# Rotary halves swapped by transfers, and selection rounds in other steps, in a fused two-block network

**Profile.** One profiled execution on the slowest core, in us unless ns is written; L12 is line 12 of the kernel. 1 busy time (PEld: TensorE's weight loads), 2 busy tenths in 40 slices (PEclk: granted clock), 3 DMA queues, 4 the chain that ended last, 5 costly groups with the idle time before them and its releaser, 6 DMA issues.

```text
span 3314.7 us, 46323 instructions
## 1 busy us (share of the span) xinstructions
PE 3274.5 (99%) x17114; PEld 2768.3 (84%) x17114; DVE 2293.3 (69%) x3656; ACT 1549.1 (47%) x2484; POOL 253.2 (8%) x302
## 2 busy tenths in 40 slices
PE   8999999999999999999999999999999999999998
PEld 6878888888998889878887898889887788878897
DVE  5777876568777767678755677467656976567574
ACT  4455434445544444345744444344434565444343
POOL 1000000000000000028200000000000670000000
PEclk9999999999999999999999999999999999999999
DMA  4333332333333333322222333333332232223332
GB/s 147 90 89 89 105 103 83 102 105 102 102 102 89 99 98 100 96 82 89 90 89 64 94 98 101 92 105 99 97 100 85 87 102 77 77 77 99 105 100 78
DMA packets 424781, 314.06 MB, mean 95 GB/s; under 512 B 15432, under 2 KB 421376, under 8 KB 424592
## 3 DMA queue, kind: packets, MB, share of 16 engines
q1 hardware_dynamic: 421264, 301.77, 30.4%
q0 software_dynamic: 2896, 8.49, 0.8%
q10 hardware_dynamic: 432, 1.31, 0.1%
HBM read 309.40 MB, written 2.13 MB: 94 GB/s over the span
## 4 chain that ended last, share of the span: by engine, by line
PE 95%; DVE 3%; ACT 1%; issue 1%; DMA 0%; DVEq 0%; SPq 0%; ACTq 0%
PE G L814 66%; PE B L863 7%; PE G L863 6%; PE G L1079 2%; PE G L1032 1%; PE G L1056 1%; PE G L1209 1%; PE B L803 1%; PE B L697 1%; PE B L725 1%; PE G L748 1%; PE B L1079 1%; DVE w_lo L2415 1%; PE G L1098 1%; PE G L803 1%
## 5 line engine op out<-in xcount | busy, mean ns | idle before, releaser
L1503 ACT ACTIVATE w_hi<-raw 128x1024 fp32r<-128x1024 f32 x421 | 445.7, 1059 | 841.3 <-PE G L814 774.0
L2415 DVE TENSOR_TENSOR w_lo<-raw,w_hi 128x1024 fp32r<-128x1024 f32 x422 | 522.8, 1239 | 421.0 <-ACT w_hi L1503 412.1
L814 PE MATMUL G<-y_hi,w_hi 128*128 128x512 f32 x1824 | 720.0, 395 | 1.5 <-DVE w_lo L2415 1.4
L814 PE MATMUL G<-y_hi,w_lo 128*128 128x512 f32 x1824 | 711.0, 390 | 0.0
L814 PE MATMUL G<-y_lo,w_hi 128*128 128x512 f32 x1824 | 710.7, 390 | 0.0
L814 PE MATMUL G<-xn_hi,w_hi 128*128 128x512 f32 x1504 | 590.4, 393 | 3.4 <-DVE w_lo L2415 3.4
L814 PE MATMUL G<-xn_hi,w_lo 128*128 128x512 f32 x1504 | 585.7, 389 | 0.0
L814 PE MATMUL G<-xn_lo,w_hi 128*128 128x512 f32 x1504 | 585.3, 389 | 0.0
L814 PEld LDWEIGHTS G<-y_hi,w_hi 128*128 128x128 f32 x1824 | 342.8, 188 | 81.9 <-issue 10.0
L814 PEld LDWEIGHTS G<-y_lo,w_hi 128*128 128x128 f32 x1824 | 342.8, 188 | 73.4 <-issue 3.6
L814 PEld LDWEIGHTS G<-y_hi,w_lo 128*128 128x128 f32 x1824 | 342.8, 188 | 71.8
(11 more groups left out here) (575 smaller groups left out, 5892.1 us busy)
## 6 DMA issues: line engine op xcount, KB each, us to landing
raw<-in_w_in SPq DMA_DIRECT2D x128, 512.0 KB, 4.4
raw<-in_ffn_w_gate SPq DMA_DIRECT2D x88, 512.0 KB, 4.0
raw<-in_ffn_w_up SPq DMA_DIRECT2D x88, 512.0 KB, 5.2
raw<-in_ffn_w_down SPq DMA_DIRECT2D x64, 512.0 KB, 4.0
raw<-in_w_mlp_up SPq DMA_DIRECT2D x32, 512.0 KB, 4.5
raw<-in_w_mlp_down SPq DMA_DIRECT2D x32, 512.0 KB, 3.9
raw<-in_xa_wkv SPq DMA_DIRECT2D x32, 512.0 KB, 4.3
raw<-in_w_out SPq DMA_DIRECT2D x24, 512.0 KB, 3.9
```

Of the source, the lines that this page charges most:

```text
L814: m = pe.matmul(bank[:, 0:n], a[:, k, kt, :], b[:, kt * S:kt * S + n], start=(kt == tiles[0] and t == 0), stop=(kt == tiles[-1] and t == 2))
L1503: act.activation(weights_part(w_hi, n + 1, k), raw_part(n + 1, k), ACT.Copy).then_inc(s_whi, 1)
L2415: dve.tensor_tensor(weights_part(w_lo, n + 1, k), raw_part(n + 1, k), weights_part(w_hi, n + 1, k).bitcast(F32), ALU.subtract).then_inc(s_ ...
```

**Timings so far.**

- median of 3 runs: 3312.47 us
- profiled execution, own time: 3316.53 us
- its span: 3314.7 us
- TensorE busy: 3274.5 us (99%)
- VectorE busy: 2293.3 us (69%)
- ScalarE busy: 1549.1 us (47%)
- GpSimd busy: 253.2 us (8%)
- granted TensorE clock, mean: 0.997

**Reference program.**

```python
for l in range(2):
    x = x + 0.5 * swiglu(...)
    h = rms_norm(x, mix_norm[l])
    (a_val, a_gate, b_gate, c_gate, b_h, q, k, v, q_idx, k_idx, w_idx) = split(h @ w_in[l])
    y_a = conformer_conv(a_val, a_gate, ...)        # 31 taps
    y_b = short_gated_conv(b_gate, c_gate, b_h, ...) # 3 taps
    q, k, q_idx, k_idx = (apply_rope(t, cos, sin) for t in (q, k, q_idx, k_idx))
    y_c = dsa_attention(q, k, v, q_idx, k_idx, w_idx)  # each query keeps its 128 best keys by index score
    x = x + concatenate([y_a, y_b, y_c]) @ w_out[l]
    x = x + memory_cross_attention(...)
    x = x + 0.5 * swiglu(...)

def apply_rope(t, cos, sin):      # heads of 64
    t1, t2 = t[..., :32], t[..., 32:]
    return concatenate([t1 * cos - t2 * sin, t2 * cos + t1 * sin])
```

**Patch.** For index query, query and key tiles the product with `rot` is left out. ScalarE, after the evacuation of such a tile, issues four transfers of 32 partitions each that write the tile with its halves swapped into one of two buffers; before that it waits for its own evacuation and, for query and key tiles, for VectorE's rotation of the tile that used the buffer before (two tiles back). The sign is in the sine table. In a step, VectorE rotates before it sums the index scores. Rounds of selection are distributed anew: for the third block (2), seven steps from 18 to 24 have one round each where three steps from 18 to 20 had two; for the last block (3), two rounds stand in step 25 and 14 in the attention, where seven stood in steps 21 to 25 and nine in the attention.

```diff
-        rope_part = at(17 * T, T)
+        rope_parts = [at(19 * T, T), at(17 * T, T)]
+        key_rope_part = at(20 * T, T)
...
-        selections |= {p: (2, range(*r)) for p, r in {12: (0, 3), 13: (3, 4), 14: (4, 7), 15: (7, 10)}.items()}
-        selections |= {p: (2, range(2 * p - 26, 2 * p - 24)) for p in range(18, 21)}
-        selections |= {p: (3, range(*r)) for p, r in {21: (0, 1), 22: (1, 2), 23: (2, 3), 24: (3, 5), 25: (5, 7)}.items()}
+        selections |= {p: (2, range(*r)) for p, r in {12: (0, 4), 13: (4, 6), 14: (6, 7), 15: (7, 9)}.items()}
+        selections |= {p: (2, range(p - 9, p - 8)) for p in range(18, 25)}
+        selections |= {25: (3, range(0, 2))}
...
-        last_selection = {i: n for n, i in enumerate((1, 5, 7, 9, 11, 13, 15, 17, 19), 7)}
+        last_selection = {i: n for n, i in enumerate((-2, 0, 1, 3, 4, 5, 7, 8, 9, 11, 13, 15, 17, 19), 2)}
...
+        swaps = [(l, key) for l in range(2) for key in [("qi", 0), ("qi", 1)] + [(x, t) for x in "qk" for t in range(4)]]
+
+        def swapped(l, key):
+
+            parity = key[1] % 2
+            return s_swap[parity], 64 * (1 + [x for x in swaps if x[1][1] % 2 == parity].index((l, key)))
...
             def rotate(l, key, among=None):
 
                 kind_, t = key
+                if kind_ != "ki":
+                    return
...
-                pe.matmul(bank[:, :], rot, rope_tile(key), start=True, stop=True)\
...
                         ins = act.activation(dst, G[2 * (n % 2) + k][:, :], ACT.Copy)
                         if k == 1:
                             ins.then_inc(s_free, 1)
+                            act.wait_ge(s_free, n + 1)
+                        else:
+                            ins.then_inc(rope_a.sem, rope_a.mark(l, *key))
+                            act.wait_ge(rope_a.sem, rope_a.at(l, *key))
+                        before = swaps.index((l, key))
+                        if key[0] != "qi":
+                            act.wait_ge(rope_v.sem, rope_v.at("tile", l, *swaps[before - 2][1]))
+                        for o in range(0, P, 32):
+                            act.dma_start(rope_parts[k][o:o + 32, :], dst[o + 32 - o % 64 * 2:o + 64 - o % 64 * 2, :]).then_inc(s_swap[k], 16)
...
-        def rope(dve, link, l, key, part):
-
-            x = rope_tile(key)
-            dve.wait_ge(full.sem, full.at("rot", l, *key))
-            dve.tensor_tensor(part, B[BANK.get(("rot", l) + key, 0)][:, :], sincos_r[:, 1, :], ALU.mult)\
-               .then_inc(rope_v.sem, rope_v.mark("rot", l, *key))
-            plain = B[BANK.get(("twice", l), 0)][:, :] if key[0] == "ki" else x
+        def rope(dve, link, l, key):
+
+            x, part = rope_tile(key), key_rope_part if key[0] == "ki" else rope_parts[key[1] % 2]
+            if key[0] == "ki":
+                dve.wait_ge(full.sem, full.at("rot", l, *key))
+                plain, other = B[BANK.get(("twice", l), 0)][:, :], B[BANK.get(("rot", l) + key, 0)][:, :]
+            else:
+                dve.wait_ge(*swapped(l, key))
+                plain, other = x, part
+            dve.tensor_tensor(part, other, sincos_r[:, 1, :], ALU.mult).then_inc(rope_v.sem, rope_v.mark("rot", l, *key))
             link(dve.tensor_tensor(x, plain, sincos_r[:, 0, :], ALU.mult))
             dve.tensor_tensor(x, x, part, ALU.add).then_inc(rope_v.sem, rope_v.mark("tile", l, *key))
...
+                    for key in rotations.get(p, ()):
+                        rope(dve, link, l, key)
                     if p in index_heads:
                         index_scores(dve, link, l, *index_heads[p])
-                    for key in rotations.get(p, ()):
-                        rope(dve, link, l, key, rope_part)
```

More of the change, by code:

```diff
@@ L199, in build_program @@
         h = sb("h", [P, KT * S])
-        consts = sb("consts", [P, 4 * P + 1])
+        consts = sb("consts", [P, 4 * P + 2])
         ones_r = sb("ones_r", [P, P], F32R)
@@ L203, in build_program @@
         ones = ones_r[:, :].bitcast(F32)
-        inv_freq = consts[:, 4 * P:4 * P + 1]
+        inv_freq, swap_sign = consts[:, 4 * P:4 * P + 1], consts[:, 4 * P + 1:4 * P + 2]
         par = sb("par", [P, 4 * P])
@@ L265, in build_program @@
         trig_v, trig_a = signal("s_angles"), signal("s_sines")
-        rope_v = signal("s_rope")
+        rope_v, rope_a = signal("s_rope"), signal("s_rope_tile_evacuated")
+        s_swap = [sem("s_even_tile_swapped"), sem("s_odd_tile_swapped")]
         conv_v, conv_a, conv_p = signal("s_conv_vector"), signal("s_conv_act"), signal("s_conv_pool")
@@ L1181, in rotate @@
                 kind_, t = key
+                if kind_ != "ki":
+                    return
                 pe.wait_ge(s_free, P0[{"qi": "qidx", "ki": "kidx"}.get(kind_, kind_) + str(l)] + t // 2 + 1)
                 bank = take(("rot", l) + key, (rope_v, ("rot", l) + key), among)
[L1184 to L1191, removed]
-                pe.matmul(bank[:, :], rot, rope_tile(key), start=True, stop=True)\
+                twice = take(("twice", l), (rope_v, ("tile", l, "ki", 0)))
+                pe.wait_ge(dsa_a.sem, dsa_a.at("twofold", l))
+                pe.wait_ge(s_free, P0[f"kidx{l}"] + 1)
+                pe.matmul(bank[:, :], twofold[:, 1, :], kw[0:64, :], start=True, stop=True)
+                pe.matmul(twice[:, :], twofold[:, 0, :], kw[0:64, :], start=True, stop=True)\
                   .then_inc(full.sem, full.mark("rot", l, *key))
@@ L2059, in _ @@
                         dst = cut(qi if name == "qidx" else qkv, 2 * i + k + (4 if name == "k" else 0))
+                        key = ({"qidx": "qi"}.get(name, name), 2 * i + k)
                         ins = act.activation(dst, G[2 * (n % 2) + k][:, :], ACT.Copy)
@@ L2069, in _ @@
                         act.wait_ge(rope_v.sem, rope_v.at("rstd_tok", l))
+                        if i == 0:
+                            act.wait_ge(rope_v.sem, rope_v.at("tile", l, "k", 2))
                         for b in range(NB):
@@ L3271, in _ @@
                         dve.wait_ge(rope_v.sem, rope_v.at("rstd", l))
-                        for c in range(2):
-                            ins = dve.tensor_tensor(sincos_r[:, c, :], sincos[:, c, :], rstd[:, :], ALU.mult)
+                        dve.scalar_tensor_tensor(sincos_r[:, 1, :], sincos[:, 1, :], swap_sign, rstd[:, :], ALU.mult, ALU.mult)
+                        ins = dve.tensor_tensor(sincos_r[:, 0, :], sincos[:, 0, :], rstd[:, :], ALU.mult)
                         link(ins)
@@ L3419, in constants @@
         if m % 64 < 32:
-            rot[m + 32, m] = -1.0
+            rot[m + 32, m] = 1.0
         else:
@@ L3424, in constants @@
     freq = np.float32(10000.0) ** (-np.arange(0, 64, 2, dtype=np.float32) / np.float32(64))
-    return np.concatenate([ident, causal, rot, qcausal, np.tile(freq, 4)[:, None].astype(np.float32)], axis=1)
+    return np.concatenate([ident, causal, rot, qcausal, np.tile(freq, 4)[:, None].astype(np.float32),
+                           np.where(i % 64 < 32, -1.0, 1.0)[:, None].astype(np.float32)], axis=1)
 NAMES = ["x", "norm_mix_g", "w_in", "b_gate", "gmlp_ln_g", "gmlp_ln_b", "gmlp_w_s", "gmlp_b_s", "lru_conv_w", "lru_conv_b",
```

**Predicted.** TensorE was taken to set the pace; per layer 16 to 17 us of new waiting against 9.1 us saved lost 7 us, taken as 4 to 5 us for fewer selection rounds, giving 3322 us, range 3303 to 3337 us.

**Effect.** Slower: a run takes 1.6% more time than it did.

The changed kernel takes 3364.85 us (median of 6 runs, 3363.06 to 3368.78) against 3312.36 us (median of 6 runs, 3311.33 to 3316.22) for the kernel before: a ratio of 1.0158, with a 95% interval of 1.0148 to 1.0169. It is 52 us slower. The profiled execution took 3368.78 us, its span is 3367.0 us. First the head and two parts of the page of the changed kernel: busy time by engine, and the chain of waits that ended last.

A forecast was written before the change was run, and what follows sets the result against it.

The forecast's parts named there:

- The direction (slower), and the chain of wait, issues, tap products and split: Six late steps of each layer: ScalarE's chain makes TensorE wait 16 to 17 us a layer; slower by over 0.2%, chance 0.62.
- One product costs TensorE 0.91 us: Input projection: a step takes 6.35 us with one swap product, 5.44 without; leaving out ten per layer saves 18.2 us.
- The issues: 1.4 us for four: ScalarE in each of the six steps: four transfer issues at an estimated 0.35 us each, 1.4 us together.
- The rotation's end 5.3 us after the split's start: VectorE in each of the six steps: the rotation's last addition ends 5.3 us after ScalarE's weight split starts.
- the fewer rounds of selection: VectorE in the late steps: fewer selection rounds shorten its part by up to 0.5 us in a step.
- 8.6 us a step, 51.6 us for six: Each of the six steps: rotation's end, issues and tap products take 8.6 us against a 5.44 us panel, 3.2 us late.
- Index queries and the attention counted as nothing: Five selection rounds moved into the attention count nothing, falling into VectorE's idle time; index-query products count within the 18.2 us saved.
- The other side, faster at 3303 us: Six steps: issues 0.1 us, rotation ends at 4.7 us, step 7.0 us; kernel 3303 us; faster by over 0.2%, chance 0.22.

**Why the prediction was right in direction and mechanism, and far too small.**

The forecast was 3322 us, between 3303 and 3337; measured were 3364.85 us, against 3312.36 before. The main cause: in six steps of each layer (those that evacuate the third query tile to the last key tile), ScalarE evacuates a tile, waits until VectorE has rotated the tile two back, which happens late in the same step, spends 2.44 us on issuing four transfers, makes its tap products, and only then splits the next weights. The steps follow each other every 10.3 to 12.3 us instead of 6.35 to 7.6 us, and TensorE waits for weights: 25.1 us lost in the first layer, 24.2 in the second, of 52 in all. The runs show that it takes both halves of the chain. Against 3313 us before and 3365 us after:

| | ScalarE issues | SyncE issues |
|---|---|---|
| ScalarE waits for the rotation two tiles back (two buffers) | 3364.85 | 3333.58 |
| rotation five tiles back, long done (five buffers) | 3322.78 | 3317.74 |

Taking away the wait brings 42 us, taking away the issues 31 us, taking away both 47 us. These do not add up because something else then sets the steps. The six steps of the first layer take 40.8 us before and 65.9 us after; with the issues on SyncE 48.9 us, with five buffers 40.1 us, with both 37.9 us. Once the wait is gone, the issues run while VectorE and GpSimd work, and these two fill the steps (39.2 and 40.0 us of 40 with five buffers and ScalarE issuing).

Point by point:

- **The direction (slower), and the chain of wait, issues, tap products and split.** Right, as the table shows.
- **One product costs TensorE 0.91 us, ten in each of two layers 18.2 us.** The size holds per step: with five buffers for the swapped tiles, SyncE issuing and GpSimd adding up only 16 of every 256 tokens, the query and key steps became 0.84 to 0.91 us shorter. But that kernel took 3303.97 us against 3313.44 us for the kernel before with the same additions left out, so only 9.5 us of the 18.2 arrived even there. The two traces show where the rest went: each layer's index products now wait 1.7 us for the index queries' rotation, about what the two products there had cost (3.5 us in two layers), and the attention's start loses 0.9 us a layer. These leave some 12 us, and the two traces are 11.5 us apart; the medians differ by 2 us less, which is within what runs of one kernel spread. The moved selection rounds alone, with the product kept and all of GpSimd's work, cost 5 us (3318.56 against 3313.34 us).
- **The issues: 1.4 us for four.** This is the term of the sum that was mis-sized most. It was scaled down from two issues of larger transfers, 0.91 us together, on the guess that a smaller transfer is cheaper to issue. Measured: 0.61 us each, 2.44 us for four, each more than the 0.46 us of an issue of 512 KB.
- **The rotation's end 5.3 us after the split's start, if anything earlier.** Measured 5.9 us in step 18 (1530.43 to 1536.34), and 5.8 to 6.8 us in the six steps. The rotation's first operation used to read the product from PSUM and took 0.68 us in all 22 cases; now, for all but the index keys, it reads SBUF and takes 1.21 us (median of 20), and the fewer rounds of selection, for which the prediction took off up to 0.5 us a step, are not on this chain at all, since they stand behind the rotation.
- **8.6 us a step, 51.6 us for six.** Measured 65.9 us from the split of step 16 to that of step 22 in the first layer, 14.3 us more: 7.2 us from the issues (3.38 us in one of the six steps), 4.3 us from the rotation's end, and 2.2 us from the two steps with index scores, which have two more evacuations on ScalarE behind the issues, 1.1 us for both; small gaps are the rest. The sum left these two out, with the index products on TensorE that take about as long.
- **Index queries and the attention counted as nothing.** The index queries give back their saving (the starts of ScalarE's splits, after minus before, go from -2.4 to 1.0 us in the first layer and from 26.8 to 28.6 us in the second, where a gain of 1.8 us each was summed), steps 14 and 15, whose wait is long over, take 5.9 us in place of 5.44 and lose 1.0 us in each layer to the issues, and from step 24 on the attention's start with its additional rounds loses 1 to 3 us.
- **The other side, faster at 3303 us.** It needed issues of 0.1 us and a rotation that ends 4.7 us after the split; the traces have 0.61 us and 5.8 us or more.

The step that failed is thus the size of the chain, above all the 1.4 us for four issues, which took 2.44 us, and next the rotation's end: a step came to 10.3 to 12.3 us in place of 8.6, and a layer lost 26 us on average, where 7 us (reduced to 4 to 5 us for fewer selection rounds) were forecast. The steps wait for nothing outside the chain, so each of its mis-sized terms counts six times in a layer, and of their sum only about 2.4 us a layer stay hidden from TensorE, whose low parts are ready that much ahead.

**What to carry to other kernels.**

A transfer is not free for the engine that issues it: count its issue time on that engine's own instruction stream, and read it from a transfer of the same kind, not from a larger one scaled down. With two buffers, ask in which step the wait for the earlier user falls; if it is the same step, the engine that waits is in lockstep with the one that frees the buffer. More buffers took it out here (42 of the 52 us); issuing from another engine, with the wait left on ScalarE, brought 31 us, and moving the wait together with the issues, with two buffers, was not run. And before work is taken off the engine that bounds a stage, see how near the second one is: here VectorE was at 38.8 us of 40 and GpSimd at 38.4, and with the chain gone none of what TensorE was spared showed until GpSimd was nearly idle as well.

**What the runs showed of the hardware.**

- **A cheap-looking transfer that is dear to issue.** 64 KB from SBUF to SBUF over 32 partitions took ScalarE 0.61 us (median of 80) to issue and landed 2.0 us later. In the trace ScalarE executes nothing else while it issues. The Trainium skill, in the page DMA: Bandwidth & Descriptors, section "Issuing engines are not separate DMA queues", says that another issuing engine saves only the sequencer's time to initiate a transfer, "which is usually small relative to the DMA itself"; here that time is 0.61 us of issue beside 2.0 us to landing, and moving it to SyncE was worth 31 us.
- **VectorE slowed by GpSimd where both operands are in SBUF.** The rotation's first operation, 128x512, took 0.68 us with one operand in PSUM while GpSimd was busy 38 us of 40, 1.22 us with both operands in SBUF, and 0.68 us again with GpSimd nearly idle; the low part of 128x1024 took 1.79 and 1.23 us. The Trainium skill, in the page SBUF — State Buffer, section "Who interferes with whom", states that a VectorE instruction with two SBUF inputs contends with a GpSimd instruction that reads SBUF; these traces agree. So moving an operand from PSUM to SBUF lengthened VectorE's work without any new instruction.
- **TensorE's clock.** In the stretch with the chain (1500 to 1540 and 1540 to 1580 us) the granted clock was 0.91 and then 0.81; right after a wait of 5.32 us products of 128x512 came every 0.42 to 0.43 us, against 0.23 us, which fits the lower of the two levels (1.2 and 2.4 GHz). Such a panel took 7.8 us in place of 5.44, but TensorE then waited another 2.9 us for the next weights, so the clock is not what set these six steps.
